# Decode attention loop interleaved with prompt output work: the filler steps moved to earlier pages, the fold behind them

## The diff under test

The filler steps move between iterations, on all three engines: the root of the first norm from b = 1 to the end of b = 0; the squares, sums and root of the second norm into b = 1; `normed` from b = 3 to 2, with `constants`; the turning of the normed rows from b = 4 to 3; the router from b = 5 to 4; the ranks from b = 7 to 5; and their VectorE steps, top weights and first selection, from behind the loop to b = 5 and 6. The sample's gain moves from b = 6 to behind the loop. On TensorE `sfold(b)` now stands behind the filler step of its iteration, and on VectorE `sample_out(b)` does. The normed rows' transpose `h2P` lies in two other ring units, and the ranks use bank 7 instead of bank 2. The loads' queue writes `values_in` and `keys_in` in another form, with the same order of loads.

```diff
--- before.py
+++ after.py
@@ -203,7 +203,7 @@
         x1 = kf
         G3 = gaf[:, 0:1536]
         spare = ring[:, 6:8, :].rearrange("p a n -> p (a n)")
-        h2P = hf[:, 0:2 * D].rearrange("p (m n) -> p m n", m=NT)
+        h2P = spare[:, 0:2 * D].rearrange("p (m n) -> p m n", m=NT)
         G1, mixed = spare[:, 0:D], spare[:, 2 * D:4 * D]
         G1S = qf[:, 2048:2560]
         h2S = hf[:, 2048:2560].rearrange("p (m n) -> p m n", m=4)
@@ -401,10 +401,10 @@
             for c in range(24, len(CHUNKS)):
                 chunk(c)
             for b in range(DB):
+                if b >= 1:
+                    values_in(b)
                 if b + 2 < DB:
                     keys_in(b + 2)
-                if b + 1 < DB:
-                    values_in(b + 1)
 
             guv = w_gate_up[0].rearrange("e (h p c k) n -> h c p e k n", h=2, c=2, k=2)
             dnv = w_down[0].rearrange("e (h p k) n -> h p e k n", h=2, k=4)
@@ -644,17 +644,6 @@
             for b in range(DB):
                 if b + 2 < DB:
                     keys(b + 2)
-                if b == 1:
-                    root(r1, 2)
-                if b == 2:
-                    for i in range(4):
-                        eng.wait_ge(s["x1_made"], i + 1)
-                        A_(piece(tokf, i), piece(x1, i), ACT.Square, accum_out=ss[:, 4 + i:5 + i]).then_inc(s["x1_sq"], 1)
-                if b == 3:
-                    root(r2, 3)
-                if b == 6:
-                    eng.wait_ge(s["topmax_made"], 1)
-                    A_(tope[:, 0:2, 0:TOPK], tope[:, 0:2, 0:TOPK], ACT.Exp).then_inc(s["topexp_made"], 1)
                 if b + 1 < DB:
                     probs(b + 1)
                 if b + 2 < DB:
@@ -666,12 +655,21 @@
                             A_(piece(G1, n // 2), B[7][:, :], ACT.Copy).then_inc(s["G1_made"], 1)
                         eng.wait_ge(s["op_ps"], n + 1)
                         A_(piece(tokf, i), B[5 + n % 2][:, :], ACT.Square, accum_out=ss[:, i:i + 1]).then_inc(s["op_sq"], 1)
-                if b == 4:
+                    root(r1, 2)
+                if b == 1:
+                    for i in range(4):
+                        eng.wait_ge(s["x1_made"], i + 1)
+                        A_(piece(tokf, i), piece(x1, i), ACT.Square, accum_out=ss[:, 4 + i:5 + i]).then_inc(s["x1_sq"], 1)
+                    root(r2, 3)
+                if b == 3:
                     for k in range(2):
                         for h in range(2):
                             eng.wait_ge(s["h2T_ps"], 2 * k + h + 1)
                             A_(h2P[:, 4 * h:4 * h + 4, 128 * k:128 * k + 128], B[5 + h][:, :].rearrange("p (m n) -> p m n", m=4),
                                ACT.Copy).then_inc(s["h2T_made"], 1)
+                if b == 4:
+                    eng.wait_ge(s["topmax_made"], 1)
+                    A_(tope[:, 0:2, 0:TOPK], tope[:, 0:2, 0:TOPK], ACT.Exp).then_inc(s["topexp_made"], 1)
 
             eng.wait_ge(s["gains_ps"], 1)
             A_(G1S, B[6][:, :], ACT.Copy).then_inc(s["G1_made"], 1)
@@ -1127,29 +1125,28 @@
                 own_heads(b)
                 if b + 2 < DB:
                     sample_max(b + 2)
-                sample_out(b)
                 if b == 0:
                     out_gained()
                 if b == 1:
                     residual()
+                    residual_rms()
                 if b == 2:
-                    residual_rms()
-                if b == 3:
                     normed()
+                    constants()
                 if b == 4:
-                    constants()
+                    top_tables(0, 2, B[7][:, 0:64], 1)
+                if b == 5:
                     link(V_.memset(rk0[:, 0:2, :], -1e6))
-                if b == 5:
-                    top_tables(0, 2, B[7][:, 0:64], 1)
+                    eng.wait_ge(s["rank_ps"], 1)
+                    link(V_.tensor_copy(before, B[7][:, 160:192]))
+                    link(TS(rk0[:, 2, :], before, -1e6, None, ALU.add))
+                    ranks(0, 2, B[7][:, 96:160], 1)
+                    top_weights(0, 2, 1)
+                if b == 6:
+                    select(0, 0, 2)
+                sample_out(b)
             eng.wait_ge(s["sy_read"], DB)
             STT(gaT[:, :, SP_:T], gaT[:, :, SP_:T], 0.5, gbT[:, :, SP_:T], ALU.mult, ALU.add).then_inc(s["merged"], 1)
-
-            eng.wait_ge(s["rank_ps"], 1)
-            link(V_.tensor_copy(before, B[2][:, 64:96]))
-            link(TS(rk0[:, 2, :], before, -1e6, None, ALU.add))
-            ranks(0, 2, B[2][:, 0:64], 1)
-            select(0, 0, 2)
-            top_weights(0, 2, 1)
 
             eng.wait_ge(s["op_sq"], 5)
             eng.wait_ge(s["G1_made"], 3)
@@ -1586,7 +1583,7 @@
                 eng.wait_ge(s["chosen_made"], 1)
                 eng.wait_ge(s["slot_made"], 1)
                 for k in range(3):
-                    ps = B[2][:, E * k:E * k + E]
+                    ps = B[7][:, 96 + E * k:96 + E * k + E]
                     for j in range(min(k, 1) + 1):
                         last = mm(ps, (tri if j == k else ones)[:, :], chosen[:, j, :], start=(j == 0), stop=(j == min(k, 1)))
                 last.then_inc(s["rank_ps"], 1)
@@ -1602,7 +1599,6 @@
                     sweights(b + 1)
                 if b + 2 == DB:
                     eng.sem_inc(s["used"], 8)
-                sfold(b)
                 if b == 0:
                     out_proj(wo)
                 if b == 1:
@@ -1614,15 +1610,15 @@
                 if b == 2:
                     eng.wait_ge(s["u_made"], 4)
                     gain_of_prompt(B[5], 3, 1).then_inc(s["gain_ps"], 1)
+                if b == 3:
+                    h2_turned()
                 if b == 4:
-                    h2_turned()
+                    router_of_prompt()
                 if b == 5:
-                    router_of_prompt()
-                if b == 6:
-                    eng.wait_ge(s["wt_made"], 6)
-                    gain_of_sample(B[6], 2).then_inc(s["gains_ps"], 1)
-                if b == 7:
                     ranks_of_prompt()
+                sfold(b)
+            eng.wait_ge(s["wt_made"], 6)
+            gain_of_sample(B[6], 2).then_inc(s["gains_ps"], 1)
             eng.wait_ge(s["sv_ps"], DB)
             eng.sem_inc(s["used"], 4)
 
```

## The program it belongs to

```python
def fox_sample(q, k, v, logf, cache_k, cache_v, cache_logf, page_table):   # 8 sequences, 256 cached rows each
    k_all = concatenate([cache_k[page_table], k]); v_all = concatenate([cache_v[page_table], v])
    ft = cumsum(log forget values)
    sc = einsum('bqhd,bkhd->bhqk', q, k_all) * scale
    p = softmax(where(mask, sc + ft_q - ft_k, -inf))
    return einsum('bhqk,bkhd->bqhd', p, v_all)

merged = sigmoid(g_a) * y_rnn + sigmoid(g_b) * y_attn
out = merged @ w_out
x = x + gate1 * rms_norm(out, g_mix_post)
h = rms_norm(x, g_ffn_pre) * (1 + scale2) + shift2
logits = h @ w_router + b_router                     # 32 experts, top 4
x = x + gate2 * rms_norm(moe(h), g_ffn_post)         # each expert: 1024 -> 2 x 1024 -> 1024
```

## The kernel as it stood

| | |
|---|---|
| median of 3 runs | 1470.25 us (1469.25 to 1474.3) |
| profiled execution: time, span | 1470.25 us, 1468.3 us |
| TensorE busy | 1381.8 us (94%) |
| VectorE busy | 346.7 us (24%) |
| ScalarE busy | 231.7 us (16%) |
| mean DMA rate over the span | 332 GB/s |
| chain that ended last, by engine | PE 76%, DMA 17%, DVE 2%, ACT 2% |

### Profiler output for the unedited kernel

The page is one execution under the profiler, slowest core; times in us unless marked ns, Lnnn a source line. Parts: engine busy times, 40 slices in busy tenths (PEclk is TensorE's granted clock), DMA queues, the critical chain, the costliest instruction groups (busy, mean ns, idle before and its releaser), DMA issues.

```text
span 1468.3 us, 15867 instructions
## 1 busy us (share of the span) xinstructions
PE 1381.8 (94%) x6315; PEld 629.1 (43%) x6315; DVE 346.7 (24%) x699; ACT 231.7 (16%) x461; POOL 25.4 (2%) x55
## 2 busy tenths in 40 slices
PE   5899899999989999999999999999999999999996
PEld 2555536666455433434334334333343333433332
DVE  3441332334243320102201111021021110120113
ACT  2011410332252210101101001011010011110102
POOL 1100000001001000000000000000000000000000
PEclk9799989999997899999999999999999999999998
DMA  8654448442436589999999999999999999999992
GB/s 288 203 212 169 154 150 279 131 173 84 153 129 234 223 353 419 427 428 428 427 426 427 429 420 428 428 427 428 427 427 428 416 428 425 423 428 427 423 428 108
DMA packets 72477, 486.83 MB, mean 332 GB/s; under 512 B 10350, under 2 KB 15206, under 8 KB 47829
## 3 DMA queue, kind: packets, MB, share of 16 engines
q1 hardware_dynamic: 70724, 480.85, 80.1%
q0 software_dynamic: 1680, 4.91, 1.0%
HBM read 481.63 MB, written 4.12 MB: 331 GB/s over the span
## 4 chain that ended last, share of the span: by engine, by line
PE 76%; DMA 17%; DVE 2%; issue 2%; ACT 2%; SPq 1%; DVEq 0%; ACTq 0%; PEldq 0%
PE bank L1730 35%; DMA ring<-in_w_gate_up_dram 16%; PE bank L1376 9%; PE bank L1695 5%; PE bank L1403 4%; PE bank L1268 4%; PE bank L1718 3%; PE bank L1696 3%; PE bank L1563 2%; PE bank L1359 2%; PE bank L1520 1%; PE bank L1371 1%; PE bank L1358 1%; PE bank L1495 1%; PE bank L1632 1%
## 5 line engine op out<-in xcount | busy, mean ns | idle before, releaser
L1730 PE MATMUL bank<-ring,work 128*64 128x512 f32 x2048 | 457.4, 600 | 17.1 <-issue 10.8
L1730 PEld LDWEIGHTS bank<-ring,work 128*64 128x64 f32 x2048 | 161.4, 138 | 290.9 <-issue 290.7
L1730 PE MATMUL bank<-ring,hT 128*64 128x512 f32 x1024 | 234.8, 606 | 13.6 <-DMA ring<-in_w_gate_up_dram 13.6
L1245 DVE TENSOR_TENSOR gbT<-gbT,bank 128x512 f32<-128x512 f32 x85 | 58.5, 688 | 453.1 <-PE bank L1718 392.5
L1376 PE MATMUL bank<-hT,ring 128*128 128x320 f32 x512 | 143.3, 439 | 5.6 <-DVEq L807 4.9
L1730 PEld LDWEIGHTS bank<-ring,hT 128*64 128x64 f32 x1024 | 76.9, 139 | 159.7 <-issue 159.7
L1376 PEld LDWEIGHTS bank<-hT,ring 128*128 128x128 f32 x512 | 97.7, 193 | 53.4 <-issue 6.8
L1214 DVE TENSOR_SCALAR work<-bank 128x512 f32<-128x512 f32 x32 | 22.0, 686 | 321.5 <-PE bank L1730 321.5
L1403 PE MATMUL bank<-hT,ring 128*128 128x320 f32 x256 | 72.4, 436 | 0.0
L1695 PE MATMUL bank<-qT,tok 128*128 128x256 f32 x256 | 72.4, 405 | 0.0
L709 ACT ACTIVATE work<-bank 128x320 f32<-128x320 f32 x16 | 7.0, 438 | 408.6 <-PE bank L1268 408.6
(11 more groups left out here) (334 smaller groups left out, 885.6 us busy)
## 6 DMA issues: line engine op xcount, KB each, us to landing
ring<-in_w_gate_up_dram SPq DMA_DIRECT2D x128, 2048.0 KB, 14.7
ring<-in_w_down_dram SPq DMA_DIRECT2D x64, 2048.0 KB, 16.8
ring<-in_w_ada_dram SPq DMA_DIRECT2D x12, 2048.0 KB, 8.1
ring<-in_w_in_dram SPq DMA_DIRECT2D x12, 2048.0 KB, 9.9
ring<-in_cache_k_dram SPq DMA_DIRECT2D x16, 512.0 KB, 6.3
ring<-in_cache_v_dram SPq DMA_DIRECT2D x16, 512.0 KB, 4.4
ring<-in_w_out_dram SPq DMA_DIRECT2D x2, 2048.0 KB, 7.8
out_dram<-tok POOLq DMA_DIRECT2D x2, 1024.0 KB, 5.2
```

The costliest lines, as they stand in the source:

```text
L1245: TTo(piece(gbf, n), piece(gbf, n), B[6 + n % 2][:, :], ALU.add).then_inc(s["scatter_read"], 1)
L1730: last = mm(bank[CAP * x:CAP * x + CAP, :], lhsT[:, CAP * x:CAP * x + CAP], rhs(x), start=start, stop=stop)
```

## Expected

It took TensorE's path ahead of the weight-stream-bound experts' stage to fix the time; losses of 5 to 6, 1 to 2 and about 3 us, less 2, 2 and 1 to 2 given back, made 1475 us, range 1464 to 1484.

## On the chip

Run time went up by 0.83%.

The changed kernel takes 1484.39 us (1480.3 to 1488.85) against 1471.24 us of the kernel before, timed beside it: 13 us more, a ratio of 1.0083 with a 95% interval of 1.0063 to 1.0102. The profiled execution of the changed kernel took 1481.11 us, with a span of 1479.1 us.

A forecast was written before the change was run, and what follows sets the result against it.

The forecast's parts named there:

- The experts' start sets the end: Experts' stage, bound by its weight stream: what shifts the first expert round was said to shift the end by as much.
- Iteration 1 loses 5 to 6 us: Sample loop, iteration 1: values' matmuls of iteration 2 expected at about 428 us instead of 422.54, 5 to 6 us lost.
- the residual and gains: VectorE in iteration 1: 2.73 us of residual and 2.47 us of gains, ahead of the product freeing the PSUM bank.
- Iteration 2 loses 1 to 2 us by the norm's operations: Sample loop, iteration 2: the norm's four operations, about 4.1 us, were said to cost 1 to 2 us more.
- The ranks cost about 3 us in iteration 5: Sample loop, iteration 5: the ranks moved there were said to cost about 3 us.
- 5 to 6 us are given back: Gains: about 2 us idle at the later root, 2 us ranks behind the loop, 1 to 2 us folds and evacuations.
- the later root: The root's old place in the loop: about 2 us of idle time there was to be given back.
- The 2 us of ranks behind the loop: Behind the sample loop: 2 us were to be given back by the ranks no longer standing there.
- The other way, in which half clock vanishes: Shorter last iterations keep TensorE dense; half clock over some 20 us vanishes, worth up to 10 us: 1464 us; faster 0.24.
- the sum of about 5 us: Whole kernel: losses in iterations 1, 2 and 5 less the time given back, about 5 us later, 1475 us.
- the three losses: Sample loop: 5 to 6 us in iteration 1, 1 to 2 us in iteration 2, about 3 us in iteration 5.

## Afterwards

### Why the prediction was right in direction and too small

The main cause: the second norm's squares, sums and root were put into iteration 1, ahead of the next sequence's work on ScalarE and VectorE, which both work in program order. The step that they hold up first is the evacuation of keys, ScalarE's copy of turned keys out of PSUM, without which TensorE cannot turn the next ones. With these norm steps alone made early in the kernel before, and everything else as it was, the time rose from 1470.6 to 1477.6 us (ratio 1.0046, interval 1.003 to 1.0063); iteration 1 (from the values of sequence 1 to those of sequence 2) grew from 8.37 to 14.74 us, with a 4.75 us wait of TensorE for the evacuation of keys and half clock behind it. That is a little over half of the whole change's 0.83%, and 5.5 of the 9.4 us by which the sample loop grew (from the values of sequence 0 to the sample's output projection, 98.7 to 108.0 us).

The second order that the change turned round, the fold and the release (VectorE's product that frees the one PSUM bank of the values) behind the filler, costs as much in time when it alone is made in the kernel before (1477.5 us, ratio 1.0048). That the norm's steps are put first rests on the loop, in single traces: 1.6 us by the fold and release alone against 5.5, and with fold and release put back ahead of the filler in the changed kernel the loop still took 107.4 us, and 67.4 instead of 70.2 from sequence 1 on, where the kernel before had 60.1.

Point by point:

- **The experts' start sets the end.** Right. The first expert matmuls came 9.8 us later, and the span grew by 10.8 us.
- **Iteration 1 loses 5 to 6 us.** The size was nearly right (8.37 to 13.17 us, 4.8 us), the reason only half. The argument put the residual and gains on VectorE, ahead of the bank's release, first. The release was done at 423.67 us and TensorE could have used it; the keys' evacuation, which the prediction named second, began at 423.98 and was the last to end. Of the 4.8 us, 3.7 are idle time; the rest is slower matmuls, which the sum did not count. With fold and release put back ahead of the filler, the kernel still took 1482.5 us instead of 1484.4.
- **Iteration 2 loses 1 to 2 us by the norm's operations.** Right: 9.86 to 11.21 us. VectorE's four operations (3.91 us) stood ahead of the release, and TensorE waited 1.55 us for it.
- **The ranks cost about 3 us in iteration 5.** The wait was there (3.1 us ahead of the values of sequence 6), but iterations 4 to 7 together grew by 0.6 us only (33.3 to 33.9 us), as the turning of the normed rows left iteration 4.
- **5 to 6 us are given back.** Idle time gave back 2.5 us: 1.6 in iteration 3, where the wait of 1.96 us at the later root shrank to 0.25, and 0.9 in iteration 4. The 2 us of ranks behind the loop were not there to be had: VectorE had done them from 474.34 to 478.89 us, beside the sample's output projection on TensorE (474.31 to 482.78), and from that projection to the first expert matmuls the kernel after takes 35.2 us instead of 34.6. TensorE's part of the ranks took 1.2 us in iteration 5 instead of 2.1 at the loop's end.
- **The other way, in which half clock vanishes.** It did not: the clock was still at 0.50 to 0.51 from 470 to 485 us. This is the step that failed most: the prediction held the clock for a possible gain and put the loss by it at nothing. The traces show a loss of 4.35 us; behind the wait of 4.2 us in iteration 1 the granted clock was 0.58 (425 to 430 us). In iteration 3 the idle time fell, and yet the iteration went from 8.53 to 11.86 us, part of it the turning of the normed rows that moved there from iteration 4, part the scores at half clock. The same 5 us of the two traces, before and after (us, PE, PEld, DVE, ACT, POOL busy, clock, DMA, GB/s):

```profile
440.00:445.00 5.00, 5.00 (x58) 2.89 (x57) 2.74 (x9) 1.38 (x3) 0.00 (x0) 1.00 0.84 299
```

```profile
440.00:445.00 5.00, 5.00 (x27) 3.42 (x19) 1.04 (x3) 1.11 (x5) 0.00 (x0) 0.50 0.33 127
```

Over the loop from sequence 1 on, idle time brought 5.7 us and the slower clock 4.35 us, so the sum of about 5 us should have been about 10 in the trace. That the idle time alone comes near the sum is partly luck: the three losses brought 8.2 us of idle time, not about 10, and the give-back was 2.5, not 5 to 6. The median, 13 us above the one before, lies 0.4 us above the range's upper bound of 1484; the range was set out from 1470.25 us, and the kernel before took 1471.24 beside this one.

The Trainium skill says in "Perfetto Trace Analysis", in the section "Tensor Engine Instruction (MATMUL, LD_WEIGHTS)", that "ACT/DVE/GPSIMD are strict FIFO". By that rule a late square holds back every evacuation behind it; the trace agrees: the evacuation of keys came 0.11 us after the root's start at 423.87 us, though TensorE had turned the last of these keys by about 420.4.

**Two orders in series.** The two parts of the change cost 0.73% (filler early, fold as before; interval 0.34 to 1.11) and 0.48% (fold behind, filler as before; 0.32 to 0.64) alone, and 0.83% together (0.63 to 1.02). By the times it is not shown that the parts fail to add up; the traces show that each wait hides the other. With the release alone put ahead, its 5.1 us of waits went, but the waits for keys grew from 6.7 us (from 370 us on) to 9.3, and a wait of 2.1 us for VectorE's probabilities came; with ScalarE's order alone put right, waits for the release grew to 7.8 us. Only with both put right was a good part won (1478.9 us), and then the queries on VectorE, held behind the sums of the norm, kept 3.0 us.

**Left open.** The medians moved by 1 to 6 us more than the loops of the profiled executions. With the fold's move alone the loop lost 1.6 us and the median 7. From the first expert matmul to the end of the span the traces show 959.5 to 963.6 us, with no difference in the code there, and no run tells why. The later filler steps (turning, router, ranks) were not timed alone; for the ranks alone back behind the loop there is no time, since in that kernel nothing kept TensorE's writes to PSUM bank 7 behind VectorE's reads of it. With all filler early (fold as before) the loop is 3.2 us longer than with the norm's steps early alone; 1.4 us of it lie in iteration 0, where the two do the same, and where the first has a granted clock of 0.80 to 0.86 from 375 to 390 us and the second 1.00.

### What to carry to other kernels

A filler step is priced on each engine by what stands behind it in that engine's program, not by the engine's mean load: ScalarE was busy for 16% of the span, and a 4 us run of squares, table load and root held TensorE for as long. Ask of each filler which buffer the next step on the main path needs from the same engine, and put the filler behind it; when two such orders are in series, putting one right moves the wait to the other. A new gap of some microseconds on TensorE can be paid twice, since the matmuls behind it may run at half clock.

### What the runs showed of the hardware that was not expected

With the norm's steps alone made early, a TensorE gap of 4.75 us (busy 0.49 of 5 us) was followed by 5 us with a mean granted clock of 0.59, in which the same group of matmuls took 1.93 us instead of 1.07. In the loop of the changed kernel the slower clock cost nearly as much as the added idle time (4.35 against 5.7 us).

A root between exponentials costs ScalarE a table load of 1.28 us each way. The Trainium skill, "ScalarE: Activation LUTs", section "What ACT_TABLE_LOAD costs", gives about 1283 ns for the load and about 2.66 us in total with a drain. The trace agrees on the load; of a drain of its size it shows nothing here, as in the changed kernel the load began at 422.57 us, 0.02 us after the end of the last read of the squares' sums (422.37 and 0.18 us), and the root began 0.02 us after the load.
